# Projections of a 64-token tile: both halves of the output columns on the two column halves of the array

## The diff under test

For the 64-token tile, each of the eight steps of a natural-layout projection becomes two matmuls, each with half of the output columns. The first writes rows 0 to 63 of the bank and the second rows 64 to 127, at columns from 0 on. ScalarE copies the two halves to their places: two copies for the gates and for v instead of one, four for `bv` instead of three. The number of points at which the generator stops stays as it was.

```diff
@@ -469,8 +469,18 @@
                     last = mm(bank[b][0:m, 0:HALF], w[:, k, c0:c0 + m], hT[:, k, half], start=(k == 0), stop=(k == KD - 1))
                 return last
 
+            def both_halves(b, w, c0, n, k):
+
+                for hf in range(2):
+                    last = mm(bank[b][hf * DEC:(hf + 1) * DEC, 0:n // 2], hT[:, k, SEQ:TOK],
+                              w[:, k, c0 + hf * n // 2:c0 + (hf + 1) * n // 2], start=(k == 0), stop=(k == KD - 1))
+                return last
+
             def proj_nat(w, c0, n, i, b):
                 for k in range(KD):
+                    if i == NT - 1:
+                        last = both_halves(b, w, c0, n, k)
+                        continue
                     last = mm(bank[b][0:ROWS[i], 0:n], hT[:, k, T0[i]:T0[i] + ROWS[i]], w[:, k, c0:c0 + n],
                               start=(k == 0), stop=(k == KD - 1))
                 return last
@@ -536,7 +546,11 @@
                 for i in range(NT):
                     o = fill(("ogz", i), turn_bank())
                     for k in range(KD):
-                        last = mm(o[0:ROWS[i], :], hT[:, k, T0[i]:T0[i] + ROWS[i]], w[:, k, :], start=(k == 0), stop=(k == KD - 1))
+                        if i == NT - 1:
+                            last = both_halves(fills["ogz", i][0], w, 0, 512, k)
+                        else:
+                            last = mm(o[0:ROWS[i], :], hT[:, k, T0[i]:T0[i] + ROWS[i]], w[:, k, :],
+                                      start=(k == 0), stop=(k == KD - 1))
                         if k == KD - 1:
                             done(last, ("ogz", i))
                             result(("ogz", i))
@@ -561,7 +575,11 @@
                 for i in range(NT):
                     o = fill(("v", i), turn_bank())
                     for k in range(KD):
-                        last = mm(o[0:ROWS[i], :], hT[:, k, T0[i]:T0[i] + ROWS[i]], w[:, k, :], start=(k == 0), stop=(k == KD - 1))
+                        if i == NT - 1:
+                            last = both_halves(fills["v", i][0], w, 0, WA, k)
+                        else:
+                            last = mm(o[0:ROWS[i], :], hT[:, k, T0[i]:T0[i] + ROWS[i]], w[:, k, :],
+                                      start=(k == 0), stop=(k == KD - 1))
                         if k == KD - 1:
                             done(last, ("v", i))
                             result(("v", i))
@@ -1340,6 +1358,13 @@
             for i in range(NT):
                 r = ROWS[i]
                 o = full(act, ("bv", i))
+                if i == NT - 1:
+                    m = (HB * DV + RANK + HC) // 2
+                    a(dtw[0:r, 0, i * HC:(i + 1) * HC], o[r:2 * r, HB * DV + RANK - m:HB * DV + RANK + HC - m], ACT.Copy)
+                    a(lrn[0:r, i, :], o[r:2 * r, HB * DV - m:HB * DV + RANK - m], ACT.Copy)
+                    a(bv[0:r, i, m:HB * DV], o[r:2 * r, 0:HB * DV - m], ACT.Copy)
+                    free(a(bv[0:r, i, 0:m], o[0:r, 0:m], ACT.Copy), ("bv", i))
+                    continue
                 a(dtw[0:r, 0, i * HC:(i + 1) * HC], o[0:r, HB * DV + RANK:HB * DV + RANK + HC], ACT.Copy)
                 a(lrn[0:r, i, :], o[0:r, HB * DV:HB * DV + RANK], ACT.Copy)
                 free(a(bv[0:r, i, :], o[0:r, 0:HB * DV], ACT.Copy), ("bv", i))
@@ -1373,7 +1398,11 @@
                     return
                 r = ROWS[n]
                 if nm == "ogz":
-                    free(a(ogz[0:r, n, :], o[0:r, :], ACT.Copy, scale=0.5), key)
+                    if n == NT - 1:
+                        a(ogz[0:r, n, 256:512], o[r:2 * r, 0:256], ACT.Copy, scale=0.5)
+                        free(a(ogz[0:r, n, 0:256], o[0:r, 0:256], ACT.Copy, scale=0.5), key)
+                    else:
+                        free(a(ogz[0:r, n, :], o[0:r, :], ACT.Copy, scale=0.5), key)
                     drained(act, key)
                     a(gth[0:r, n, :], ogz[0:r, n, :], ACT.Tanh).then_inc(S("gates_tanh"), 1)
                     return
@@ -1386,7 +1415,11 @@
                 else:
                     dst = o_pk[0, 0, at] if n < NT - 1 else o_sk[0, 0]
                     src, sem = knat[0:r, n, :], "k_out"
-                free(a(src, o[0:r, :], ACT.Copy), key)
+                if key == ("v", NT - 1):
+                    a(src[:, 256:512], o[r:2 * r, 0:256], ACT.Copy)
+                    free(a(src[:, 0:256], o[0:r, 0:256], ACT.Copy), key)
+                else:
+                    free(a(src, o[0:r, :], ACT.Copy), key)
                 drained(act, key)
                 store(dst.rearrange("t h d -> t (h d)"), src, sem)
 
```

## The program it belongs to

```python
proj = rms_norm(x) @ w_in                      # x: 512 + 64 tokens, w_in: 1024 x columns
aq, ak, av, bq, bk, bv, bglr, bog, cz, cxbc, cdt = split(proj)
att = band_attention(aq, ak, av)               # 8 heads of 64
go  = rms_norm(gla(bq, bk, bv, gate(bglr))) * silu(bog)      # linear attention, chunks of 64
sy  = rms_norm(ssd(conv(cxbc), cdt) * silu(cz))              # state space mixer
x   = x + concat(att, go, sy) @ w_out
x   = x + moe(rms_norm(x))                     # 4 groups of 4 experts, 2 of a group chosen
y   = rms_norm(x)
```

## The kernel as it stood

| | before |
|---|---|
| median of three runs | 619.94 us (618.9 to 621.99) |
| the profiled execution's own time | 622.17 us |
| its span | 620.6 us |
| mean granted TensorE clock | 0.95 |
| TensorE matmul busy | 535.6 us (86%) |
| VectorE busy | 276.0 us (44%) |
| ScalarE busy | 171.8 us (28%) |
| GpSimd busy | 106.1 us (17%) |

### One profiled run, no edit

One profiled execution on the slowest core, in us unless ns is written; L12 is line 12 of the kernel. 1 busy time (PEld: TensorE's weight loads), 2 busy tenths in 40 slices (PEclk: granted clock), 3 DMA queues, 4 the chain that ended last, 5 costly groups with the idle time before them and its releaser, 6 DMA issues.

```text
span 620.6 us, 8564 instructions
## 1 busy us (share of the span) xinstructions
PE 535.6 (86%) x3138; PEld 294.8 (48%) x3138; DVE 276.0 (44%) x790; ACT 171.8 (28%) x447; POOL 106.1 (17%) x145
## 2 busy tenths in 40 slices
PE   1999999989999998889999999962989999999600
PEld 1786775536777774334555555541323333333100
DVE  1601365666675754534456555328314343222204
ACT  5302244232323222123344333110111221221203
POOL 4000002323241412100000000002712212112111
PEclk9999999999999999989999999975899999999955
DMA  7852105003003003072553011877298999997457
GB/s 250 294 177 84 52 8 197 0 2 135 1 1 136 2 3 136 19 238 93 179 202 146 35 69 51 338 272 250 50 353 258 343 368 353 335 347 272 69 102 262
DMA packets 63968, 100.56 MB, mean 162 GB/s; under 512 B 10333, under 2 KB 43280, under 8 KB 63894
## 3 DMA queue, kind: packets, MB, share of 16 engines
q1 hardware_dynamic: 53306, 76.43, 35.5%
q0 software_dynamic: 4464, 13.39, 9.1%
q10 hardware_dynamic: 6156, 10.19, 4.5%
HBM read 85.53 MB, written 17.61 MB: 166 GB/s over the span
## 4 chain that ended last, share of the span: by engine, by line
PE 46%; DMA 5%; issue 5%; DVE 3%; POOL 2%; ACT 1%; ACTq 1%; SPq 0%; POOLq 0%; DVEq 0%
PE bank L929 11%; PE bank L831 9%; PE bank L950 6%; PE bank L564 5%; PE bank L776 2%; PE bank L795 2%; PE bank L759 2%; PE bank L913 2%; PE bank L853 1%; DMA weight_ring<-x_rows 1%; PE bank L815 1%; DMA slot_tokens<-token_and_weight,router_index 1%; POOL slot_tokens L1268 1%; DMA x_rows<-expert_y,rows_to_add 1%; DMA x_rows<-gate_up,rows_to_add 1%
## 5 line engine op out<-in xcount | busy, mean ns | idle before, releaser
L929 PE MATMUL bank<-weight_ring,expert_xT 128*32 128x512 f32 x336 | 79.3, 599 | 0.0
L929 PE MATMUL bank<-gate_up,expert_xT 128*32 128x512 f32 x432 | 72.2, 606 | 1.3 <-ACT expert_xT L1550 0.6
L552 PE MATMUL bank<-hT,weight_ring 128*128 128x288 f32 x256 | 69.9, 410 | 0.0
L831 PE MATMUL bank<-weight_ring,mixT 128*128 128x512 f32 x128 | 60.0, 602 | 0.0
L552 PEld LDWEIGHTS bank<-hT,weight_ring 128*128 128x128 f32 x256 | 47.0, 190 | 10.9 <-issue 0.5
L1167 POOL TENSOR_TENSOR small<-small 128x1 f32<-128x1 f32 (+5 forms) x25 | 16.7, 674 | 207.5 <-DVE small L1621 207.5
L469 PE MATMUL bank<-hT,weight_ring 128*128 128x288 f32 x192 | 47.6, 408 | 1.1 <-ACT gla_v L1345 0.7
L950 PE MATMUL bank<-down,expert_hiddenT 128*32 128x512 f32 x288 | 43.6, 595 | 0.9 <-ACT expert_hiddenT L1546 0.9
L469 PEld LDWEIGHTS bank<-hT,weight_ring 128*128 128x128 f32 x192 | 36.2, 190 | 11.8 <-issue 1.5
L564 PE MATMUL bank<-weight_ring,hT 128*128 128x512 f32 (+1 forms) x80 | 40.8, 630 | 0.0
L539 PE MATMUL bank<-weight_ring,hT 128*128 128x512 f32 (+1 forms) x80 | 38.5, 598 | 0.0
(11 more groups left out here) (327 smaller groups left out, 840.0 us busy)
## 6 DMA issues: line engine op xcount, KB each, us to landing
down<-in_exp_w_down SPq DMA_DIRECT2D x12, 1024.0 KB, 13.5
weight_ring<-in_w_in SPq DMA_DIRECT2D x5, 2048.0 KB, 8.4
gate_up<-in_exp_w_gate SPq DMA_DIRECT2D x18, 512.0 KB, 9.3
gate_up<-in_exp_w_up SPq DMA_DIRECT2D x18, 512.0 KB, 10.7
weight_ring<-in_exp_w_gate SPq DMA_DIRECT2D x14, 512.0 KB, 8.3
weight_ring<-in_exp_w_up SPq DMA_DIRECT2D x14, 512.0 KB, 9.8
weight_ring<-in_w_out SPq DMA_DIRECT2D x2, 2048.0 KB, 8.5
down_ring<-in_exp_w_down SPq DMA_DIRECT2D x4, 1024.0 KB, 8.8
```

Source lines behind the costliest of these rows:

```text
L552: last = mm(o[:, 0:HALF], w[:, k, j * P:(j + 1) * P], hT[:, k, half], start=(k == 0), stop=(k == KD - 1))
L831: last = mm(bank[3][0:ROWS[i], 0:512], mixT[:, k, T0[i]:T0[i] + ROWS[i]], ring(G_WO0 + hf, 512)[:, k, :], start=(k == 0), stop=(k == KD - 1))
L929: last = mm(o[t, :], xgT[:, q % 2, k, t], w[:, k], start=(k == 0), stop=(k == KD - 1))
```

## Measured

New time over old: 0.9906, so faster.

The changed kernel takes 614.09 us (median of 15 runs, 612.15 to 618.49) against 620.46 us before in the same runs (15, 617.64 to 624.04). The ratio is 0.9906, interval 0.9886 to 0.9926: 5.8 us faster (4.6 to 7.1), or 6.4 us by the medians. The profiled execution took 613.87 us, its span 612.3 us.

The account below looks back on a forecast made before the run. The prediction took TensorE to set the pace where the change acts; about 8.5 us of its time saved left 1.3 + 1.0 + 2.5 = 4.8 us on the path. It forecast 615.1 us, range 611.5 to 618.5.

Parts of the forecast that it names:

- The price of a pair: Half-column matmuls run two at once: a pair of 256 columns should take about 0.44 us, the second half nearly free.
- The 276-column tile of the linear attention's v: Linear attention's v projection, 64-token tile: halving eight matmuls saves some 1.7 us; ScalarE's fourth copy leaves 1.3 us.
- The gates' tile: Filler in the linear-attention levels: of 3.4 us, three matmuls before GpSimd's wait give nothing, five give 1.0 us in all.
- The attention v's tile: Attention loop, where TensorE runs without gaps: 3.4 us saved, 0.9 us allowed for late softmax results, so 2.5 us.
- The sum: Total over the three split tiles: 1.3 + 1.0 + 2.5 = 4.8 us, and what follows moves up with it.
- All three allowances, for copies, chain and softmax: Deductions: 0.4 us for ScalarE's copies, chain leaving 0.2 of 0.43 us per level, 0.9 us for late softmax results.
- The way to slower: Emptied filler leaves TensorE waiting; its clock falls for one 15.5 us slice, costing 8 us, ending at 623; slower: 0.04.

## Afterwards

### Why the prediction was right in its total, and which terms were off

The prediction was 615.1 us, 4.8 us faster, as a sum of the three 64-token tiles that the change splits; the kernel came to 614.09 us, 5.8 us faster by the ratio (4.6 to 7.1). The main cause of the gain is that matmuls of the two column halves run at the same time. With the same half-width matmuls and copies, but all eight steps of the first half queued ahead of all eight of the second, the kernel took 618.73 us, ratio 0.999 (0.9967 to 1.0013); with the halves side by side the ratio is 0.9906 (0.9886 to 0.9926).

- **The price of a pair.** From the output projection's last tile (eight pairs of 512 columns in 7.02 us) it was put at 0.44 us for 256 columns. The chain of waits has two steps in 0.86 us, so 0.43 us, against 0.86 us for one step before. This held.
- **The 276-column tile of the linear attention's v.** Forecast 1.3 us: 1.7 us of matmuls less 0.4 us for ScalarE's fourth copy. The trace has 1.64 us (4.62 to 2.98 us from first load to next projection). TensorE's wait for ScalarE grew only from 0.69 to 0.88 us, 0.19 us instead of 0.4, and the matmuls without that wait gave 1.83 us: half of the 3.9 us that the prediction read for them is 1.95 us, so its 1.7 us was low from the start. This tile alone measured 617.94 us against 620.0 us before, ratio 0.9977 (0.9956 to 0.9998).
- **The gates' tile.** Forecast 1.0 us: nothing from the three steps ahead of the wait for GpSimd's decayed q, 0.2 us from each of five levels. (A level is a matmul of the linear attention's decayed q and k; one step of the gates' tile stands behind each, to fill TensorE's time.) The first part held to the hundredth: 3.92 us from the first load to the first level in both profiles, the wait growing from 1.13 to 2.40 us. The second was too small: the five levels went from 8.13 to 6.63 us, 0.3 us each, so the chain through VectorE, ScalarE and GpSimd took 0.13 of the 0.43 us and not 0.23. In another execution, with this tile alone split, the granted clock fell after that longer wait and the levels took 7.63 us. That kernel measured 619.03 us, ratio 0.9985 (0.9969 to 1.0002), which by itself shows no gain.
- **The attention v's tile.** Forecast 2.5 us: 3.4 us less 0.9 us for late softmax results. The traces have 3.13 us, so the 0.9 us was about 0.3 us. Alone it measured 617.19 us, ratio 0.9956 (0.9936 to 0.9977).
- **The sum.** 1.64 + 1.50 + 3.13 = 6.27 us by the two profiles, and 1.4 + 0.9 + 2.7 = 5.0 us by the three kernels with one tile each; the whole change has 5.8 us, and the intervals hold both sums. All three allowances, for copies, chain and softmax, were too large, so the forecast came out about 1 us short, near the lower edge of what the interval allows. All erred the same way, so nothing cancelled.
- **The way to slower.** It was that emptied filler would leave TensorE waiting and its clock falling, at 8 us. The kernel did not come out slower. A fall behind the lengthened wait was seen in one execution, that with the gates' tile alone split: the granted clock of 0.58 over 3.5 us cost 1.0 us in the five levels (7.63 against 6.63 us), because two of them were slow; nothing behind them was. That the longer wait brings the fall is not shown: after the same wait the changed kernel's profile kept 1.00.
- **What the profiles overstate.** The spans differ by 8.3 us. Of this 1.64 us came from a clock of 0.55 on the path at the attention's start in the one profiled execution before, at 622.17 us above its median; with v's tile alone split, and so the same code up to there, the four instructions of v's projection that follow take 1.88 us instead of 3.31 us. Another 0.6 us lie behind the output projection, and no cause is shown for them.

### What to carry to other kernels

Where a projection has 64 stationary columns, split its output columns in two, put the halves on the two column halves of the array, and queue the two matmuls of a step as neighbours. Here a float32 step of 512 columns went from 0.86 to 0.43 us, and the order alone decided it: the same matmuls one half after the other gave a ratio of 0.999, side by side 0.9906. Count the saving where TensorE's queue is the pace; ahead of a wait for another engine it only lengthened that wait (1.13 to 2.40 us). Ask of the copies out of the bank only what the next matmul will wait for: a fourth copy cost 0.19 us of waiting, where 0.4 us had been allowed.

### What was not expected of the hardware

A change between 128-column and 64-column stationary operands costs TensorE time. The kernel before shows it by itself. In the linear attention a level's matmul (256 columns, 0.43 us) alternates with one filler step of 512 columns (0.86 us). With a filler of 128 stationary columns the next level starts after 1.29 us, the sum of the two; with one of 64 it starts after 1.63 us, at a granted clock of 1.00 both times:

```profile
104.80 0.59 PE L633 MATMUL bank<-gla_q_decayed,gla_k_decayed 128*128 128x256 f32 x2
...
106.09 0.59 PE L633 MATMUL bank<-gla_q_decayed,gla_k_decayed 128*128 128x256 f32 x2
...
137.52 0.70 PE L633 MATMUL bank<-gla_q_decayed,gla_k_decayed 128*128 128x256 f32 x2
...
139.15 0.70 PE L633 MATMUL bank<-gla_q_decayed,gla_k_decayed 128*128 128x256 f32 x2
```

So the two changes of a level cost 0.34 us together. With the gates' tile alone split it is alike: an undisturbed level of 1.21 us holds 0.86 us of matmuls. There the two instructions of a level take 0.63 us from their start to that of a 64-column pair behind them (139.60 to 140.23), and 0.43 us when a 128-column matmul follows (144.79 to 145.22, the start of the next projection's matmuls); the pair itself takes 0.58 us until the next level (140.23 to 140.81), against 0.43 us inside a queue of its own kind. By these rows a change costs some 0.15 to 0.20 us. The Trainium skill, TensorEngine Tiling (Array Packing), section Key Properties, says that a change of tiling mode drains TensorE; these rows agree and give the price in these levels.

The granted clock can fall after one wait of 2.41 us (0.58 over 3.5 us, with the gates' tile alone split) and also stay at 1.00 after a wait of 2.40 us, in the profile of the changed kernel. The code of these levels is the same in both, so what the same wait costs can differ from one execution to another.
